# Turning the FFN's hidden tiles and the attention weights by row halves into two banks of PSUM

### What does this kernel compute?

```python
def _swiglu(h, w_gate, w_up, w_down):           # 6 times: D 1024, d_ff 2816
    return (silu(h @ w_gate) * (h @ w_up)) @ w_down

# attention of the first block's two mixers, 24 heads of width 64 in 3 groups
m = max(logits, axis=-1)
p = exp(logits - m)
s = sum(p, axis=-1)
o = einsum("bnrhqk,bnkrhe->bnqrhe", p, v) / s    # and a softmax over the 3 groups
```

### What does the change do?

The transpose of a 128 x 128 block, one instruction before, becomes two: rows 0 to 63 and rows 64 to 127, each against a 64 x 64 identity. The two halves go to different banks of PSUM, 64 columns each. This is done for the FFN units 0 to 9 (`turn_both`; the last unit of an FFN keeps `turn_h`) and for the weights of the first block's two mixers (`PT1`). The turns of both tiles now stand behind one wait. The evictions read the new layout: `hidden` and `low` become two instructions each (one for each half of the hidden columns), and the weights' eviction reads columns of two banks.

```diff
+        def turned_last(i):
+            return pair(i)[:, :].rearrange("p (t x) -> p t x", t=2)[:, :, 0:UC].rearrange("p t (f q) -> p t f q", f=2)
         def turned(i):
-            return pair(i)[:, :].rearrange("p (t x) -> p t x", t=2)[:, :, 0:UC].rearrange("p t (f q) -> p t f q", f=2)
+            return pair(i)[:, :].rearrange("p (e x) -> p e x", e=2)[:, :, 0:UC]\
+                .rearrange("p e (f t q) -> p f t e q", f=2, t=2)
+        def by_row_half(h):
+            return h.rearrange("p f (t e q) -> p f t e q", t=2, e=2)
+        PT1 = PB[:, :].rearrange("p (e x) -> p e x", e=2)[:, :, 0:6 * HD].rearrange("p e (b q) -> p b e q", b=6)
...
-                    A(by_tile(hid(cH, i)), turned(i), ACT.Copy).then_inc(hH_done, 2)
+                    for f in range(2):
+                        m = A(by_row_half(hid(cH, i))[:, f], turned(i)[:, f], ACT.Copy)
+                    m.then_inc(hH_done, 2)
...
-                if nb == 6 and s % 2:
-                    A(weights_t(s, 4, 6), PT[:, 4 * P:6 * P], ACT.Copy)
-                    nb = 4
-                A(weights_t(s, 0, nb), PT[:, 0:nb * P], ACT.Copy).then_inc(pt_done, 1)
+                if blk == 1:
+                    n1 = 4 if s % 2 else nb
+                    if n1 < nb:
+                        A(weights_t(s, n1, nb).rearrange("p (b e q) -> p b e q", e=2, q=HD), PT1[:, n1:nb], ACT.Copy)
+                    n1 = min(n1, nb)
+                    A(weights_t(s, 0, n1).rearrange("p (b e q) -> p b e q", e=2, q=HD), PT1[:, 0:n1], ACT.Copy)\
+                        .then_inc(pt_done, 1)
+                else:
+                    A(weights_t(s, 0, nb), PT[:, 0:nb * P], ACT.Copy).then_inc(pt_done, 1)
...
-                    V.tensor_tensor(by_tile(hid(cL, i)), turned(i), by_tile(hid(cH, i)).bitcast(F32), ALU.subtract)\
-                        .then_inc(hL_done, 2)
+                    for f in range(2):
+                        m = V.tensor_tensor(by_row_half(hid(cL, i))[:, f], turned(i)[:, f],
+                                            by_row_half(hid(cH, i))[:, f].bitcast(F32), ALU.subtract)
+                    m.then_inc(hL_done, 2)
...
+                def turn_both(i):
+                    pe.wait_ge(h32_done, (fo * NG + i) * 2 + 2)
+                    for f in range(2):
+                        for t in range(2):
+                            for e in range(2):
+                                r = slice(e * HD, (e + 1) * HD)
+                                m = nc.tensor.transpose(turned(i)[:, f, t, e], hs[r, t, f * P:(f + 1) * P], ident[r, r])
+                    m.then_inc(hT_done, 2)
...
-                    turn_h(i - 1, 0)
-                    turn_h(i - 1, 1)
+                    turn_both(i - 1)
...
-                    c0 = b * P if blk == 1 else b // nb * (w + 1) + b % nb * P
-                    i = nc.tensor.transpose(PT[:, b * P:(b + 1) * P], S[:, s % 2, c0:c0 + P], ident[:, :])
+                    if blk == 1:
+                        for e in range(2):
+                            r = slice(e * HD, (e + 1) * HD)
+                            i = nc.tensor.transpose(PT1[:, b, e], S[r, s % 2, b * P:(b + 1) * P], ident[r, r])
+                    else:
+                        c0 = b // nb * (w + 1) + b % nb * P
+                        i = nc.tensor.transpose(PT[:, b * P:(b + 1) * P], S[:, s % 2, c0:c0 + P], ident[:, :])
```

More of the change, by code:

```diff
@@ L892, in hidden @@
                         after(b + down_unit(i - 2))
-                    A(by_tile(hid(cH, i)), turned(i), ACT.Copy).then_inc(hH_done, 2)
+                    for f in range(2):
+                        m = A(by_row_half(hid(cH, i))[:, f], turned(i)[:, f], ACT.Copy)
+                    m.then_inc(hH_done, 2)
                 def hidden_tile(i, t):
                     act.wait_ge(hT_done, (fo * NG + i) * 2 + t + 1)
-                    A(by_tile(hid(cH, i))[:, t], turned(i)[:, t], ACT.Copy).then_inc(hH_done, 1)
+                    A(by_tile(hid(cH, i))[:, t], turned_last(i)[:, t], ACT.Copy).then_inc(hH_done, 1)
                 if s - 1 not in BARE:
@@ L1455, in low @@
                     dve.wait_ge(hH_done, (fo * NG + i) * 2 + 2)
-                    V.tensor_tensor(by_tile(hid(cL, i)), turned(i), by_tile(hid(cH, i)).bitcast(F32), ALU.subtract)\
-                        .then_inc(hL_done, 2)
+                    for f in range(2):
+                        m = V.tensor_tensor(by_row_half(hid(cL, i))[:, f], turned(i)[:, f],
+                                            by_row_half(hid(cH, i))[:, f].bitcast(F32), ALU.subtract)
+                    m.then_inc(hL_done, 2)
                 def low_tile(i, t):
                     dve.wait_ge(hH_done, (fo * NG + i) * 2 + t + 1)
-                    V.tensor_tensor(by_tile(hid(cL, i))[:, t], turned(i)[:, t], by_tile(hid(cH, i))[:, t].bitcast(F32),
+                    V.tensor_tensor(by_tile(hid(cL, i))[:, t], turned_last(i)[:, t], by_tile(hid(cH, i))[:, t].bitcast(F32),
                                     ALU.subtract).then_inc(hL_done, 1)
@@ L1972, in turn_h @@
                     for f in range(2):
-                        m = nc.tensor.transpose(turned(i)[:, t, f], hs[:, t, f * P:(f + 1) * P], ident[:, :])
+                        m = nc.tensor.transpose(turned_last(i)[:, t, f], hs[:, t, f * P:(f + 1) * P], ident[:, :])
                     m.then_inc(hT_done, 1)
+                def turn_both(i):
[6 more added lines that the diff above has]
+                    m.then_inc(hT_done, 2)
                 def down(i, t, h):
```

### What does the profiler show before the change?

The page is one execution under the profiler, slowest core; times in us unless marked ns, Lnnn a source line. Parts: engine busy times, 40 slices in busy tenths (PEclk is TensorE's granted clock), DMA queues, the critical chain, the costliest instruction groups (busy, mean ns, idle before and its releaser), DMA issues.

```text
span 2054.6 us, 28634 instructions
## 1 busy us (share of the span) xinstructions
PE 2022.3 (98%) x11517; PEld 1738.2 (85%) x11517; DVE 1437.4 (70%) x1824; ACT 1016.7 (49%) x1282; POOL 36.9 (2%) x78
## 2 busy tenths in 40 slices
PE   7999999999999999999999999999999999999998
PEld 7788788999878878887899997888788798998887
DVE  5877788778778677767877886555655679756554
ACT  4444544543644364445455446445644568646443
POOL 0000000000000000000000000000000000000000
PEclk9999999999999999999999999999999999999999
DMA  9787698549687758768865686554756444556652
GB/s 324 259 286 247 196 295 255 150 149 300 203 272 260 246 168 282 256 205 262 276 200 154 205 287 204 185 185 144 230 192 193 136 148 139 185 190 199 195 185 82
DMA packets 355928, 438.02 MB, mean 213 GB/s; under 512 B 9571, under 2 KB 323371, under 8 KB 355796
## 3 DMA queue, kind: packets, MB, share of 16 engines
q1 hardware_dynamic: 350592, 420.51, 62.7%
q0 software_dynamic: 4160, 14.23, 3.2%
q10 hardware_dynamic: 1044, 1.46, 0.2%
HBM read 435.05 MB, written 1.11 MB: 212 GB/s over the span
## 4 chain that ended last, share of the span: by engine, by line
PE 88%; DVE 5%; ACT 3%; DMA 1%; DVEq 1%; issue 1%; SPq 0%; ACTq 0%
PE PA L1863 6%; PE PC L1863 6%; PE PA L1865 6%; PE PC L1865 6%; PE PA L1864 6%; PE PC L1864 6%; PE PB L1863 6%; PE PB L1865 6%; PE PB L1864 6%; PE PA L1856 5%; PE PA L1857 4%; PE PA L1858 4%; PE PC L1894 3%; PE PC L1856 2%; PE PC L1857 2%; PE PC L1858 2%
## 5 line engine op out<-in xcount | busy, mean ns | idle before, releaser
L1222 DVE TENSOR_TENSOR lo<-raw,hi 128x2048 fp32r<-128x2048 f32 x274 | 626.6, 2289 | 209.3 <-ACT hi L732 209.1
L732 ACT ACTIVATE hi<-raw 128x2048 fp32r<-128x2048 f32 x277 | 529.5, 1912 | 256.6 <-PE PC L1865 112.1
L1248 DVE SCALAR_TENSOR_TENSOR acc<-raw,cs,acc 128x256 f32<-128x256 f32 x448 | 217.1, 485 | 34.9 <-issue 1.3
L1863 PE MATMUL PA<-hi,nn 128*128 128x512 f32 (+1 forms) x528 | 210.7, 399 | 8.1 <-DVE nn L1330 7.1
L1856 PE MATMUL PA<-nn,hi 128*128 128x256 f32 x720 | 209.3, 291 | 2.2 <-ACT q L1124 1.3
L1865 PE MATMUL PA<-hi,nn 128*128 128x512 f32 (+1 forms) x528 | 206.0, 390 | 0.0
L1864 PE MATMUL PA<-lo,nn 128*128 128x512 f32 (+1 forms) x528 | 205.5, 389 | 0.0
L1857 PE MATMUL PA<-nn,lo 128*128 128x256 f32 x720 | 203.7, 283 | 0.0
L1858 PE MATMUL PA<-nn,hi 128*128 128x256 f32 x720 | 203.7, 283 | 0.0
L1863 PE MATMUL PB<-hi,nn 128*128 128x512 f32 x400 | 157.9, 395 | 1.6 <-DVE nn L1330 1.6
L1865 PE MATMUL PB<-hi,nn 128*128 128x512 f32 x400 | 156.1, 390 | 0.0
(11 more groups left out here) (321 smaller groups left out, 3991.0 us busy)
## 6 DMA issues: line engine op xcount, KB each, us to landing
raw<-in_w_in SPq DMA_DIRECT2D x90, 1024.0 KB, 6.1
raw<-in_ada_w SPq DMA_DIRECT2D x66, 1024.0 KB, 7.4
raw<-in_ffn_w_gate SPq DMA_DIRECT2D x88, 512.0 KB, 4.1
raw<-in_ffn_w_up SPq DMA_DIRECT2D x88, 512.0 KB, 5.2
raw<-in_ffn_w_down SPq DMA_DIRECT2D x44, 1024.0 KB, 5.2
raw<-in_ffn_w SPq DMA_DIRECT2D x88, 512.0 KB, 4.9
raw<-in_ffn_w SPq DMA_DIRECT2D x22, 1024.0 KB, 5.0
raw<-in_w_o SPq DMA_DIRECT2D x12, 1024.0 KB, 6.4
```

The costliest lines, as they stand in the source:

```text
L732: A(paired(n, parts_of(n)[0]), raw_of(n), ACT.Copy).then_inc(hi_done, 1)
L1222: V.tensor_tensor(paired(n, l), raw_of(n), paired(n, h.bitcast(F32)), ALU.subtract).then_inc(lo_done, 1)
L1248: i = V.scalar_tensor_tensor(o, w[:, k, :], cs[:, k:k + 1], o, ALU.mult, ALU.add)
L1863: MM(o, xl, wh[:, c0:c0 + w], start=first, stop=False, skip_group_check=True)
```

### What were the times without the change?

| | |
|---|---|
| median of 3 runs | 2055.55 us (2055.55 to 2057.3) |
| the profiled execution, its own time | 2056.36 us |
| its span in the profile | 2054.6 us |
| TensorE (PE) busy | 2022.3 us, 98% of the span |
| weight loads of TensorE (PEld) busy | 1738.2 us, 85% |
| VectorE (DVE) busy | 1437.4 us, 70% |
| ScalarE (ACT) busy | 1016.7 us, 49% |
| PE's share of the chain that ended last | 88% |

### Faster or slower?

Change in run time: +0.22%.

| | before | after |
|---|---|---|
| median | 2056.99 us (9 runs) | 2061.52 us (9 runs, 2060.41 to 2063.01) |
| ratio | 1 | 1.0022, 95% interval 1.0013 to 1.0031 |
| span in the profile | 2054.6 us | 2059.5 us |

What follows compares the result with a forecast made beforehand. TensorE, busy 98% of the span, was taken to bound the kernel. Split pairs gain nothing and 70 edges of 0.17 us add 12 us to 2055.5, giving 2067 us, range 2038 to 2092.

Steps and rivals of the forecast that it cites:

- The direction, slower: Whole kernel: slower by over 0.2%, chance 0.55, against 0.28 for faster by over 0.2% and 0.17 for within 0.2%.
- 60 FFN units would each pay an edge: FFN: the weight loader stands idle 0.17 us before each split turn group, as it does before the logits.
- Two eviction instructions in place of one: ScalarE and VectorE: the extra eviction instructions should cost almost nothing, since both engines have room in these stages.
- The dearer return to full rows: TensorE behind split turns: going back to full-row work costs more, hinted by the logits; set against some overlap, without a size.
- a pair costs about what one turn cost, limited by its loads, and no gain: TensorE, FFN and mixers: 128 weight columns are loaded twice per block, so none of the possible 21 us goes.
- the mixers: Mixer turns: pairs gain nothing, and about ten groups not followed by logits pay 0.17 us each.
- The way to the other side: TensorE: pairs overlap fully in load and stream, the change of shape is free; 21 us less, about 2035 us.

### Why was the prediction right in direction and wrong in size?

In this part a pair is the two half turns of one 128 x 128 block, and an edge is a place where TensorE goes from full-row work to half-row work or back.

**The direction, slower, and the cause in the FFN were right.** The forecast said that 60 FFN units would each pay an edge when TensorE changes from full rows to halves, 0.17 us each, 10.2 us together. The main cause of the measured loss is this edge: around the 60 turn groups the distance between up matmuls grew from 586 to 711 ns and the next one from 314 to 335, with what follows together 9.2 us in the trace. The FFN's split alone was timed at +7.0 us (ratio 1.0038, interval 1.0023 to 1.0053). Splitting the same half turns into two groups, with twice the edges and the same turns, took the kernel to 38.7 us above the one before, of which 7.3 us are a wait for data. Two eviction instructions in place of one, without any split turn, changed nothing (0.9999, interval 0.9989 to 1.0008), as the forecast said.

**That 10.2 us came so near to 9.2 is luck: inside a unit, the gain of the pairs hides in dearer edges.** From start to start, in ns: before, up matmul to first turn 230, three turns 109 each, last turn to up matmul 29. After: to the first pair 319, then 112, 61 and 63 from pair to pair, and 157 from the last pair to the up matmul. So the edges cost 89 ns on the way in, 50 between the first two pairs, 128 on the way out and 21 at the second up matmul, 0.29 us together and not 0.17; and each step from block to block gives back 47, 0.14 us in a unit and not nothing. The dearer return to full rows, which the forecast set against some overlap without a price, is 149 ns of this, 9 us in 60 units. The Trainium skill, "TensorE: Matmul & The Clock Gate", Part 3, "The mechanism", says that a weight load is pulled ahead of running matmuls where their row groups differ, or into the background weight buffer. The trace agrees for the half-row loads among themselves: those of the second pair start 55 ns behind the first pair, whose records last 272 ns. Behind a full-row matmul the first of them came late, with 0.35 us of idle loader, where a full-row load had been hidden (it started 4 ns behind the start of the matmul ahead of it).

**The step that failed is "a pair costs about what one turn cost, limited by its loads, and no gain".** A pair costs 62 ns where a turn cost 109: both its loads and both its streams run side by side, and a half-row load of 128 columns fits into 62 ns. The forecast had read the contrary from the logits, where six half-row records needed 0.64 us to the next matmul, as long as six full turns. That distance holds the way out: the last logits record started 0.44 us after the first, the last of the six full turns 0.60 us, and the edge behind the logits took the difference. The logits also stream 128 columns each, where a half turn streams 64, and four of the six share one half. The rows tell which of the two, load or stream, sets the price. Per step, a full turn (128 columns loaded, 128 streamed) takes 109 ns, a logits record within its half (128 and 128) 111 ns, a half turn (128 and 64) 62 ns. The value products ahead of the turns, which the kernel before already held, load 64 columns and stream 128, and within their half they start every 109 ns as well:

```profile
358.15 0.88 PE L2061 MATMUL PC<-pT,v 128*64 128x128 f32 x12
```

So among these records the price goes with the columns streamed, and the loads were not the limit.

**The term that was mis-sized by this step is the mixers.** The forecast gave them no gain in the 22 groups followed by logits and 10 x 0.17 = 1.7 us of loss in the others. Measured from the trace they won 4.5 us, and with their part of the change alone the kernel took 2052.32 us against 2058.09 (ratio 0.9971, interval 0.9961 to 0.9981). Logits work in row halves, so turns ahead of them share their edge and keep the 47 ns of each block after the first: 232 ns for six blocks, 93 for three. Eight of the other ten groups stand behind value products that use column halves, where an edge was paid before already (0.20 us from the last product to the first turn in both kernels), and these too won 115 ns each. Only the two groups between plain projections lost, 35 ns each. So 10.2 + 1.7 = 12 us forecast stand against 9.2 - 4.5 = 4.7 in the trace and 4.5 timed.

**The way to the other side**, pairs that overlap fully and no cost for the change of shape, was half true: the overlap came, the cost stayed.

### What carries over to other kernels?

Splitting small transposes by row halves pays where the work beside them is already split, and loses where it stands between full-row matmuls. Here the edges cost 0.29 us a group of the FFN and each block after the first gains 47 ns, so by an estimate a lone group needs about seven blocks to break even; the measured groups of four blocks lost 0.15 us, and those of six 0.06 us (35 ns up to the first matmul behind them, 22 at the second). When you read the price of a form of work from a short group, read from start to start inside it and price the edges apart; a distance to the next instruction of another kind mixes the two. Ask, too, whether the group that you read from loads and streams as many columns as the one that you plan. A change made in two places is best timed in both alone: here the mixers' part alone is a faster kernel (-5.8 us), and the FFN's part spoils it.

### What did the runs show of the hardware?

- Among turns and value products a step costs what is streamed, not what is loaded: 109 ns with 128 columns streamed, whether 128 or 64 are loaded, and 62 ns for a pair of half turns that load 128 columns each and stream 64 (granted clock 0.999).
- Half-row turns pair up whatever their order in the program: with four of one half and then four of the other, the two first records started 13 ns apart instead of 3, and a unit took 724 ns instead of 711. That the other half overtakes is an inference, since the trace doesn't name the rows.
- A change between full rows and row halves exposes a load at both ends: in the FFN 89 ns more on the way in, 50 between the first two pairs, 128 on the way out, and 21 at the second matmul. How much of each is the load and how much the matmuls draining was not separated.
- The edge belongs to the change of shape and not to the turns: behind a full-row projection matmul the next record starts after 120 ns if it is a full turn, and after 210 if it is a half turn, 210 if it is a logits record and 209 if it is a value product on column halves. The last two could be read in the kernel before.
- Whether the two halves need different banks of PSUM to run side by side was not tried.
